# Seven-product gate panels in the gated perceptrons, two panels in flight, and GpSimd's rescaling in four pieces

**Trace summary.** How to read it: one execution, slowest core, us unless ns; L and a number is a source line. 1 busy time by engine, 2 the same in 40 slices (tenths; PEclk the granted TensorE clock), 3 DMA queues, 4 the chain that set the end, 5 groups by cost and what they waited for, 6 DMA issues and landing times.

```text
span 1962.5 us, 29944 instructions
## 1 busy us (share of the span) xinstructions
PE 1928.8 (98%) x12504; PEld 1281.4 (65%) x12504; DVE 1124.7 (57%) x1547; ACT 810.1 (41%) x1313; POOL 339.4 (17%) x355
## 2 busy tenths in 40 slices
PE   8999999999999999999999999999999999999997
PEld 5655655657676654886567666648766586666576
DVE  6666786656477642245767765523565668656224
ACT  6443411445355531133545544312464545444222
POOL 1011111410034320024011511100500124211001
PEclk9999999999999999999999999999999999999999
DMA  7211200232312322322230323323111123232321
GB/s 251 86 65 65 79 29 22 86 129 87 129 64 87 126 99 99 108 108 87 68 120 30 129 87 129 108 93 144 44 65 47 41 86 108 87 129 87 121 94 44
DMA packets 28241, 179.83 MB, mean 92 GB/s; under 512 B 2961, under 2 KB 7185, under 8 KB 7185
## 3 DMA queue, kind: packets, MB, share of 16 engines
q1 hardware_dynamic: 27312, 170.93, 24.5%
q10 hardware_dynamic: 512, 4.94, 0.7%
q0 software_dynamic: 288, 2.10, 0.3%
HBM read 175.86 MB, written 2.10 MB: 91 GB/s over the span
## 4 chain that ended last, share of the span: by engine, by line
PE 67%; DVE 1%; ACT 1%; issue 0%; ACTq 0%; DVEq 0%
PE psum_a L422 17%; PE psum_a L424 17%; PE psum_a L423 17%; PE psum_b L422 4%; PE psum_b L424 4%; PE psum_b L423 4%; PE psum_b L559 2%; PE psum_b L1171 1%; PE psum_a L1125 0%; PE psum_a L1190 0%; PE psum_b L570 0%; PE psum_a L1238 0%; PE psum_a L1245 0%; PE psum_den L1171 0%; PE psum_b L850 0%; PE psum_b L722 0%
## 5 line engine op out<-in xcount | busy, mean ns | idle before, releaser
L2015 DVE SCALAR_TENSOR_TENSOR W_PARTS<-W,W_PARTS 128x2048 f16<-128x2048 f32 x111 | 255.2, 2301 | 306.3 <-ACT W_PARTS L1346 306.2
L1346 ACT ACTIVATE W_PARTS<-W 128x2048 f16<-128x2048 f32 x111 | 211.0, 1904 | 275.0 <-PE psum_a L424 272.7
L422 PE MATMUL psum_a<-U,W_PARTS 128*128 128x512 f16 (+1 forms) x808 | 301.6, 373 | 1.5 <-DVE U L2135 1.5
L423 PE MATMUL psum_a<-U,W_PARTS 128*128 128x512 f16 (+1 forms) x808 | 301.4, 373 | 0.0
L424 PE MATMUL psum_a<-U,W_PARTS 128*128 128x512 f16 (+1 forms) x808 | 301.4, 373 | 0.0
L422 PE MATMUL psum_a<-ARENA,W_PARTS 128*128 128x256 f16 (+1 forms) x860 | 269.1, 313 | 2.3 <-DVE ARENA L2668 2.3
L424 PE MATMUL psum_a<-ARENA,W_PARTS 128*128 128x256 f16 (+1 forms) x860 | 269.0, 313 | 0.0
L423 PE MATMUL psum_a<-ARENA,W_PARTS 128*128 128x256 f16 (+1 forms) x860 | 268.9, 313 | 0.0
L2975 POOL TENSOR_TENSOR ARENA<-ARENA 128x512 f16<-128x512 f32 x76 | 108.0, 1431 | 430.8 <-ACT ARENA L1480 430.7
L424 PEld LDWEIGHTS psum_a<-U,W_PARTS 128*128 128x128 f16 x808 | 79.1, 98 | 90.4
L422 PEld LDWEIGHTS psum_a<-U,W_PARTS 128*128 128x128 f16 x808 | 79.1, 98 | 87.7 <-issue 4.1
(11 more groups left out here) (376 smaller groups left out, 4044.7 us busy)
## 6 DMA issues: line engine op xcount, KB each, us to landing
W<-weights SPq DMA_DIRECT2D x159, 1024.0 KB, 4.8
CON<-const ACTq DMA_DIRECT2D x1, 3071.5 KB, 12.9
X<-x_in SPq DMA_DIRECT2D x4, 256.0 KB, 4.0
X<-x_in SPq DMA_DIRECT2D x1, 1024.0 KB, 8.0
U<-dft POOLq DMA_DIRECT2D x1, 1024.0 KB, 5.8
ARENA<-dft POOLq DMA_DIRECT2D x1, 1024.0 KB, 5.4
U<-mem_in ACTq DMA_DIRECT2D x1, 1024.0 KB, 4.8
y_out<-U SPq DMA_DIRECT2D x2, 512.0 KB, 2.9
```

The costliest lines, as they stand in the source:

```text
L422: nc.tensor.matmul(out, left(0), right(0), start=first, stop=False, skip_group_check=goes_on)
L423: nc.tensor.matmul(out, left(0), right(1), start=False, stop=False, skip_group_check=goes_on)
L1346: nc.scalar.activation(HOMES[home_of[g]][:, 0, :], W[g % 2][:, :], ACT.Copy, scale=W_SCALE).then_inc(sem("panel_high"), 1)
L2015: nc.vector.scalar_tensor_tensor(out=home[:, 1, :], in0=W[g % 2][:, :], scalar=W_SCALE, in1=home[:, 0, :], op0=ALU.mult, op1=ALU.subtract) ...
```

**Timings so far.**

| what | value |
|---|---|
| median of three runs | 1964.82 us |
| the profiled execution: its time / its span | 1964.29 us / 1962.5 us |
| TensorE busy | 1928.8 us (98%), granted clock 0.995 of 2.4 GHz |
| VectorE / ScalarE / GpSimd busy | 1124.7 (57%) / 810.1 (41%) / 339.4 us (17%) |
| weight panel load, issue to landing, median of 159 | 4.8 us |
| part of a seven-product tile added by VectorE (L2093), mean of 81 | 423 ns |
| largest single wait of TensorE in the waits by line | 2.3 us, for GpSimd at L2930 |

**Computes.**

```python
D_FF_2 = 2816   # ((-(-8 * 1024 // 3) + 255) // 256) * 256

def swiglu(x, w_gate, w_up, w_down):
    return (jax.nn.silu(x @ w_gate) * (x @ w_up)) @ w_down

x = layer_norm(ALPHA * x + y, ln_mix_g[layer], ln_mix_b[layer])
x = layer_norm(ALPHA * x + swiglu(x, ffn_w_gate[layer], ffn_w_up[layer], ffn_w_down[layer]),
               ln_ffn_g[layer], ln_ffn_b[layer])
```

**Patch.** In each gated perceptron the gate panels 2 to 10 become seven-product panels as well: nineteen of them follow plain gate panel 1 (up 1, gate 2, up 2, ... up 10). Even and odd ones have block homes of their own (the odd ones in W_PARTS) and banks of their own (the odd ones in psum_den and two of the four psum_a). TensorE's order inside a panel is q1, q5, q7 of the panel before, q2, q6, q4 of the panel before, q3. Silu is now applied to assembled gate tiles by ScalarE in three pieces. GpSimd rescales X in four pieces of four tiles, behind hidden tiles 5, 7, 9 and 11. The first perceptron (not gated) keeps its order. A wait on GpSimd's zeroing of AT is counted on another semaphore.

```diff
-        PART = [SQ[:, n, :] for n in range(3)]
+        PART = lambda at, i: SQ[:, 3 if i == 1 and at % 2 else i, :]
+        ODD_RAW = W_PARTS[:, 0, :].bitcast(F16).rearrange("p (l b k c) -> p l b k c", l=2, b=4, k=4)
+        ODD_SUMS = W_PARTS[:, 1, 0:3 * BLOCK].bitcast(F16).rearrange("p (l b k c) -> p l b k c", l=2, b=3, k=4)
...
-                    self.pairs = [(("gate", j), ("up", j)) for j in range(1, groups)]
+                    self.plain, self.sevens = ("gate", 1), [("up", 1)]
+                    for j in range(2, groups):
+                        self.sevens += [("gate", j), ("up", j)]
                 else:
                     self.pairs = [(("up", j), ("up", j + 1)) for j in range(2, groups, 2)]
-                self.seven = {b: seven_before + n for n, (_, b) in enumerate(self.pairs)}
+                    self.sevens = [seven for _, seven in self.pairs]
+                self.seven = {key: seven_before + n for n, key in enumerate(self.sevens)}
...
+                for name in ("q1", "q5", "q7", "q2", "q6", "q4", "q3"):
+                    if name not in ("q7", "q4"):
+                        seven_order.append((n, name))
+                    elif at:
+                        seven_order.append((n - 1, name))
+            if M.gated:
+                seven_order += [(n, "q7"), (n, "q4")]
...
+        def last_read(M, at):
+
+            if not M.gated:
+                return sem("tile_21"), at + 1
+            if at % 2 == 0:
+                return sem("tile_21"), tiles_21[M.name] + at // 2 + 1
+            return sem("gate_ready"), gates_before[M.name] + 3 * (at // 2 + 1)
+
+        def home_free(eng, last):
+
+            eng.wait_ge(*(last if isinstance(last, tuple) else released[last]))
+
+        def blocks_view(M, at, l, first, end):
+
+            if not second_set(M, at):
+                return M.blocks[:, l, first:end]
+            if first in (S1, S2, S4):
+                return ODD_SUMS[:, l, first - S1:end - S1]
+            shift = A11 if first < S1 else A22 - 2
+            return ODD_RAW[:, l, first - shift:end - shift]
+
+        def second_set(M, at):
+
+            return M.gated and at % 2 == 1
...
-                def one_of_seven(name):
+                def one_of_seven(at, name):
                     block, right = source[name]
+                    chain, one, two = seven_banks[second_set(M, at)]
+                    out = {"q2": one, "q5": two, "q3": two}.get(name, chain)
                     opens = name in ("q1", "q5", "q2")
                     for i in range(4):
-                        last = product(out_of[name][:, 0:HALF], lambda l: M.blocks[:, l, block, i, :], lambda l: right(l)[:, i, :],
+                        last = product(out[:, 0:HALF], lambda l: blocks_view(M, at, l, block, block + 1)[:, 0, i, :], lambda l: right(l)[:, i, :],
                                        opens and i == 0, i == 3, not opens)
                     last.then_inc(sem("seven_done"), 1)
 
-                def first_five(key):
-
+                def sixth(at):
+
+                    key = M.sevens[at]
+                    pe.wait_ge(sem("panel_low"), panel_of[(M.name,) + key] + 1)
+                    pe.wait_ge(sem("part_read"), 3 * M.seven[key] + 3)
+                    pe.wait_ge(sem("v_low"), 4 * MLPS[M.norm] + 3)
+                    one_of_seven(at, "q7")
+
+                def seventh(at):
+
+                    pe.wait_ge(sem("tile_added"), 3 * M.seven[M.sevens[at]] + 3)
+                    pe.wait_ge(sem("v_low"), 4 * MLPS[M.norm] + 4)
+                    one_of_seven(at, "q4")
+
+                def seven_panel(at):
+
+                    key = M.sevens[at]
                     n, g = M.seven[key], len(released)
                     panel_of[(M.name,) + key] = g
                     home_of.append(IN_BLOCKS)
-                    earlier.append(None)
-                    released.append((sem("seven_done"), 7 * n + 7))
+                    earlier.append((last_in.get(0), last_in.get(1)) if M.gated and at == 1 else None)
+                    released.append((sem("seven_done"), seven_at[n, "q4"]))
+                    if second_set(M, at):
+                        last_in[0] = g
+                        last_in[1] = sem("seven_done"), seven_at[n, "q3"]
                     pe.wait_ge(sem("blocks_low"), 2 * n + 1)
-                    if n:
-                        pe.wait_ge(sem("tile_21"), n)
-                    one_of_seven("q1")
+                    if not M.gated and at:
+                        pe.wait_ge(*last_read(M, at - 1))
+                    elif at > 1:
+                        pe.wait_ge(*last_read(M, at - 2))
+                    one_of_seven(at, "q1")
                     pe.wait_ge(sem("blocks_low"), 2 * n + 2)
                     pe.wait_ge(sem("v_low"), 4 * MLPS[M.norm] + 1)
-                    if n:
-                        pe.wait_ge(sem("tile_added"), 3 * n - 1)
-                    one_of_seven("q5")
-                    one_of_seven("q2")
+                    if not M.gated:
+                        if at:
+                            pe.wait_ge(sem("tile_added"), 3 * (n - 1) + 2)
+                    elif at > 1:
+                        pe.wait_ge(sem("tile_added"), 3 * (n - 2) + 2)
+                    elif at == 1:
+                        for freed, uses in spare:
+                            pe.wait_ge(freed, uses)
+                    one_of_seven(at, "q5")
+                    if M.gated and at:
+                        sixth(at - 1)
+                    one_of_seven(at, "q2")
                     pe.wait_ge(sem("part_read"), 3 * n + 1)
                     pe.wait_ge(sem("v_low"), 4 * MLPS[M.norm] + 2)
-                    one_of_seven("q6")
+                    one_of_seven(at, "q6")
+                    if M.gated and at:
+                        seventh(at - 1)
                     pe.wait_ge(sem("part_read"), 3 * n + 2)
-                    one_of_seven("q3")
-
-                def sixth(key):
-
-                    pe.wait_ge(sem("panel_low"), panel_of[(M.name,) + key] + 1)
-                    pe.wait_ge(sem("part_read"), 3 * M.seven[key] + 3)
-                    pe.wait_ge(sem("v_low"), 4 * MLPS[M.norm] + 3)
-                    one_of_seven("q7")
-
-                def seventh(key):
-
-                    pe.wait_ge(sem("tile_added"), 3 * M.seven[key] + 3)
-                    pe.wait_ge(sem("v_low"), 4 * MLPS[M.norm] + 4)
-                    one_of_seven("q4")
+                    one_of_seven(at, "q3")
 
                 for key in [("mean", M.norm, 1), ("sum", M.norm, 0), ("sum", M.norm, 1)][0 if M.gated else 1:]:
                     pe.wait_ge(B.freed_sem(key), B.freed_at(key))
-                before = None
...
+                before = len(M.sevens) - 1
+                seven_banks = [psum_b]
+                if M.gated:
+                    plain_panel(M.plain)
+                    spare = [(A.free[(A.n + i) % 4], (A.n + i) // 4) for i in range(2)]
+                    seven_banks.append([psum_den] + [A.banks[(A.n + i) % 4] for i in range(2)])
+                    for at in range(len(M.sevens)):
+                        seven_panel(at)
...
+            def gate_silu(M, key, part):
+
+                n, j, at = M.seven[key], key[1], M.sevens.index(key)
+                tile = TS[:, 2 * (j % 2) + (part > 0)]
+                if part < 2:
+                    act.wait_ge(sem("tile_added"), 3 * n + 2 + part)
+                    src = tile = tile if part == 0 else tile[:, HALVES[1]]
+                    nc.scalar.activation(tile, src, ACT.Silu).then_inc(sem("gate_ready"), 1)
+                else:
+                    seven_done(act, n, "q4")
+                    if j >= 3:
+                        act.wait_ge(*last_read(M, 2 * j - 6))
+                    nc.scalar.activation(tile[:, HALVES[0]], banks_of(M, at)[0][:, 0:HALF], ACT.Silu, scale=-DESCALE).then_inc(sem("gate_ready"), 1)
...
+            def sevens_high(M):
...
+                for at in range(2, len(M.sevens)):
+                    key, before, following = M.sevens[at], M.sevens[at - 1], M.sevens[at + 1:at + 2]
+                    rest_high(M, key)
+                    read_part(M, key, 0)
+                    if second_set(M, at - 1):
+                        hidden_high(M, M.sevens[at - 2][1], (1,))
+                    read_part(M, key, 1)
+                    for next_one in following:
+                        raw_high(M, next_one)
+                        sums_high(M, next_one)
+                    if not following:
+                        split(panel_of[(M.name,) + key] + 1)
+                    if second_set(M, at - 1):
+                        gate_silu(M, before, 0)
+                    read_part(M, key, 2)
+                    if second_set(M, at - 1):
+                        gate_silu(M, before, 1)
+                        gate_silu(M, before, 2)
+                    else:
+                        hidden_high(M, before[1], (0,))
...
```

(186 more changed lines are left out.)

214 lines of the change are left out of this document (128 added, 86 removed).

**Predicted.** TensorE was taken to bound the kernel where the change acts: 21.4 us of matmuls saved, less 2.7 us in the pairs and 3.0 us at the starts, leaves 15.7 us, or 1949 us, range 1943 to 1959 us.

**After the run.** The kernel now needs 0.71% more time.

The changed kernel takes 1977.17 us (median of 5 runs, 1975.90 to 1981.83), against 1964.78 us for the kernel before in 5 runs. The ratio is 1.0071, with a 95% interval of 1.0055 to 1.0087. The forecast was 1949 us.

A forecast was written before the change was run, and what follows sets the result against it.

The forecast's parts named there:

- 0.15 us of loss: Steady pairs of panels: TensorE sets the pace, with 0.15 us lost for each of 18 pairs, 2.7 us.
- the start of each perceptron: Start of each gated perceptron: about 1.5 us lost while VectorE prepares input-sum splits and two panels; 3.0 us in all.
- TensorE's saving: Eighteen gate panels, nine in each perceptron: 10.36 us becomes 9.17 us, 18 x 1.19 = 21.4 us, all on the path.
- VectorE's work: Pair of panels: VectorE's work rises from about 11.4 to 17.3 us, beside TensorE's 18.3 us.
- The weight buffer: Behind a panel's last low part: load takes 4.8 us, next block sums stand 4 to 6 us of VectorE work later.
- The rescaling in four pieces: GpSimd in the gated perceptrons: its pieces stay off the path.
- The other side: Pairs: waits make VectorE set 19.7 us; with 2 us lost at each start, about 1972 us; chance of slower 0.07.

**Why the prediction was wrong.**

**The direction was wrong.** The forecast was 1949 us, faster; the kernel took 1977.17 us, 12.4 us more than before. Two steps failed. The prediction let TensorE set a steady pair of a gate and an up panel, with 0.15 us of loss, and priced the start of each perceptron at 1.5 us. In the runs VectorE and the weight buffer set both: the pair took 19.54 us in place of 18.34 and so kept nothing of what the change saves, and the start, from the end of up panel 1 to the end of up panel 2, took 26.79 us, 8.5 more than TensorE needs. In each perceptron the two losses are of one size, 8.4 us in seven pairs and 8.5 us at the start. The first swallows most of the gain; the second is what made the kernel slower than before.

**In the steady pairs the main cause is a loop of VectorE and the weight load, made too long by GpSimd.** A pair of panels took 19.54 us after the change, the same as the 19.53 us before it, though TensorE alone needs 18.34. For each of the pair's two panels VectorE makes four block sums (2.7 us) and the last low part (1.2 us), which frees the buffer; the buffer is loaded (4.7 us), and the next block sums need what lands in it. Behind one of the two releases VectorE's other work is shorter than the load, and it waits 1.1 us; behind the other its work takes about 5.1 us and the load is hidden. With sums at full speed the loop is 3.9 + 4.7 + 3.9 + 5.1 = 17.6 us, under TensorE's 18.34. But GpSimd makes the low parts of two hidden tiles just then, and two of the sums take 1.53 in place of 0.69 us. That is 1.7 us more and brings the loop to some 19.3 us. With GpSimd's work in the perceptrons cut to a sixteenth and the loads whole, each pair took 18.34 us and the kernel 1955.47 us. With GpSimd whole and loads that land in 2.3 us, a pair took 18.34 to 18.55 us and the kernel 1960.92 us. So in the pairs each of the two brakes hurt only with the other there.

The Trainium skill, in "SBUF — State Buffer", section "SBUF: two separate sides", says that a VectorE instruction with two SBUF inputs and a GpSimd instruction that reads SBUF share a pair of ports as an exclusive lock: the one that starts first has it for its whole length and the other blocks. The trace agrees for these sums: one that began at 1128.63 us beside a GpSimd subtraction of 1128.07 to 1129.61 us ended at 1130.16 us, 0.55 us after it, and with GpSimd light the same sum never took more than 694 ns. It does not agree for GpSimd's rescaling: a sum of two parts of W that began at 1131.65 us, inside a rescaling of 1131.17 to 1132.59 us, took its usual 0.68 us.

**TensorE's saving was right in the pair.** The prediction counted 1.19 us less for each of 18 gate panels, 21.4 us in all. Where nothing held TensorE back, the pair took 18.34 us against the predicted 18.3. With GpSimd's work and the loads cut and the start reordered the kernel took 1948.24 us, 15.2 us under the kernel before. Its starts still cost 1.5 us each beyond 18.34; where the other 3 us of the 21.4 stayed is open.

**VectorE's work was priced by rows of an engine that was alone.** The prediction gave a pair 17.3 us of VectorE's work, by sums of 0.69 us. With GpSimd light VectorE was busy for 16.5 us of a pair, so as work alone that was not too low. In the changed kernel it was busy for 18.3 us of a pair of 19.55, and waited 1.1 us for a landing. The 0.15 us of loss allowed for each pair, 2.7 us in all, was really 1.2 us a pair, 8.4 us in seven pairs of one perceptron.

**The weight buffer was seen and not added up.** The prediction said that the load takes 4.8 us and that 4 to 6 us of VectorE's work stand between. It did not close the loop: that slack is VectorE's time, so whatever lengthens VectorE's part outside that gap lengthens the loop by as much, and the pair too once the loop is above TensorE's 18.34 us.

**The start lost 8.5 us a perceptron, not 1.5.** VectorE has two panels and the splits of the input sums to do, two of its instructions are slowed by 1.6 us in all beside GpSimd, it waits 2.61 us for the fourth panel's load, and TensorE idles 4.34 us and falls to 1.2 GHz. That fall is not what cost the time. With one add of VectorE moved ahead, the start took 25.34 us in the first perceptron, where the clock stayed at 2.4 GHz, and 25.29 us in the second, where it fell for 3.4 us; the kernel took 1977.74 us, no less than before that move. Releasing a buffer some 8 us earlier gave 4.3 us (1972.83). With light GpSimd alone the start still took 24.80 us and with short loads alone 24.91; with both and both reorderings 19.82, which is the 1.5 us of loss that was forecast. So these four things together account for 7.0 of the 8.5 us; how the last 5 us divide between them was not separated.

**The rescaling in four pieces was right as a side matter.** Put alone into the kernel before it gave 1964.05 against 1964.37 us. The slow sums stand beside the hidden low parts, which were there before the change; what the change did was to bring VectorE's sums to the same moment in each pair, and to leave VectorE too little spare time to hide them.

**The other side was named and underrated.** The prediction's slow case, VectorE setting a pair of 19.7 us and 1972 us in all, is close to what happened (19.54 and 1977); it had a chance of 0.07. It rested on waits for products and landings and did not have GpSimd's slowing in it, and it allowed 2 us for a start that lost 8.5, so its nearness is in part luck.

**What to carry to other kernels.**

When a change moves the work of a pair of panels from 60% to 95% of another engine, write down the loop through its buffers (release, load, next use) and add it up, with slack counted as zero; an average of busy time does not show it. Price that engine's two-input instructions by their slowest rows beside GpSimd as well as by their mean: in the kernel before, one of these sums already showed 1.53 us, once in each gated perceptron. A stall of TensorE that drops its clock need not cost more than the stall: here the same start took 25.29 us with the fall and 25.34 us without, as VectorE set the pace. So find the engine that sets the pace and mend that one first.

**What was not expected of the hardware.**

A VectorE sum of two SBUF tiles of 512 columns took 1.53 us in place of 0.69 when it began behind a GpSimd subtraction of two SBUF tiles, and GpSimd's own took 1.54 us beside VectorE's work and 1.16 us where VectorE was idle. The low part of 1024 columns took 2.18 us beside two such subtractions and 1.41 us beside GpSimd's rescaling, in place of 1.22. Adds that read PSUM and SBUF stayed at 0.42 us all through. TensorE's granted clock fell to 1.2 GHz behind an idle stretch of 4.34 us and also behind one of 3.38 us. With an idle stretch of 2.6 us as the longest it went both ways in one and the same run: it stayed at 2.4 GHz at the start of the first gated perceptron (2.62 us) and fell at that of the second (2.65 us).
